# mLSTM stage: masks, first scores, norm and transposes of each head moved among the sums of another head

## The diff under test

VectorE adds the masks of head h+1 after the third sum of head h. TensorE makes scores 0 and 1 of head h+1 after sums 6 and 7 of head h. The statistics of a head are taken directly after its sums; its square root is taken by ScalarE in the next head, after the spread copies; its reciprocal, scaling and gating stand on VectorE after the second sum of the next head; its transposes stand on TensorE after the fifth. The transposes have a PSUM tile of their own (`turn`), for which the two spread tiles become one.

```diff
@@ -1437,11 +1437,12 @@
     weight = [st.sb(f"weight{r}", [P, SEQ + P]) for r in range(W_RING)]
     h_sum = st.sb("h_sum", [P, TILES, ML_HEADS, ML_DIM])
     dens = [st.sb(f"den{r}", [P, 2]) for r in range(2)]
-    stats = st.sb("stats", [P, TILES, ML_HEADS, 6])
-    mean_var = st.sb("mean_var", [P, TILES, ML_HEADS, 2])
+    stats = st.sb("stats", [P, TILES, 6])
+    mean_var = st.sb("mean_var", [P, TILES, 2])
     rstd = st.sb("rstd", [P, 2, TILES, ML_HEADS])
     score = [st.ps(f"score{r}", [P, SEQ]) for r in range(2)]
-    spread_ps = [st.ps(f"spread{r}", [P, WIDTH]) for r in range(2)]
+    spread_ps = st.ps("spread", [P, WIDTH])
+    turn_ps = st.ps("turn", [P, 4, ML_DIM])
     h_ps = [st.ps(f"h{r}", [P, 2, ML_DIM + 1]) for r in range(2)]
     names = "spread spread_copied masked weighed scored applied summed h_read std rooted gated turned y_copied chain normed".split()
     s = {n: st.sem(n) for n in names}
@@ -1456,8 +1457,8 @@
                 for i in range(4):
                     d, half = i // 2, i % 2
                     n = 4 * h + i
-                    at_least(pe, s["spread_copied"], n - 1)
-                    nc.tensor.matmul(spread_ps[n % 2][:, :], pick[:, h, :], run_max[d][:, half * WIDTH:(half + 1) * WIDTH],
+                    at_least(pe, s["spread_copied"], n)
+                    nc.tensor.matmul(spread_ps[:, :], pick[:, h, :], run_max[d][:, half * WIDTH:(half + 1) * WIDTH],
                                      start=True, stop=True).then_inc(s["spread"], 1)
 
             def scores(h, i):
@@ -1480,32 +1481,56 @@
                 last.then_inc(s["summed"], 1)
 
             spread(0)
+            def turn(h):
+
+                for half in range(2):
+                    n = 2 * h + half
+                    pe.wait_ge(s["gated"], n + 1)
+                    at_least(pe, s["y_copied"], n)
+                    for t in range(4 * half, 4 * half + 4):
+                        last = nc.tensor.transpose(turn_ps[:, t % 4, :], h_sum[:, t, h, :], ident[:, :])
+                    last.then_inc(s["turned"], 1)
+
+            scores(0, 0)
+            scores(0, 1)
             for h in range(ML_HEADS):
-                for i in range(TILES):
+                for i in range(2, TILES):
                     scores(h, i)
                 if h + 1 < ML_HEADS:
                     spread(h + 1)
                 pe.wait_ge(s["applied"], (h + 1) * TILES)
                 for j in range(TILES):
                     sums(h, j)
-            for t in range(TILES):
-                pe.wait_ge(s["gated"], t + 1)
-                at_least(pe, s["y_copied"], t - 1)
-                for h in range(ML_HEADS):
-                    last = nc.tensor.transpose(score[t % 2][:, h * P:(h + 1) * P], h_sum[:, t, h, :], ident[:, :])
-                last.then_inc(s["turned"], 1)
+                    if j >= TILES - 2 and h + 1 < ML_HEADS:
+                        scores(h + 1, j - TILES + 2)
+                    if j == TILES // 2 and h >= 1:
+                        turn(h - 1)
+            turn(ML_HEADS - 1)
 
         @block.scalar
         def _(act):
-            for h in range(ML_HEADS):
-                if h >= 1:
-                    act.wait_ge(s["weighed"], TILES * h)
-                    act.wait_ge(s["masked"], 2 * h)
+            def take_head(h):
+
+                act.wait_ge(s["std"], h + 1)
+                nc.scalar.activation(rstd[:, 1, :, h], rstd[:, 0, :, h], ACT.Sqrt).then_inc(s["rooted"], 1)
+                for half in range(2):
+                    act.wait_ge(s["turned"], 2 * h + half + 1)
+                    nc.scalar.activation(y_t[:, ML_HEADS + h, half * WIDTH:(half + 1) * WIDTH],
+                                         turn_ps[:, :, :].rearrange("p t e -> p (t e)"), ACT.Copy,
+                                         scale=norm_g[:, h:h + 1]).then_inc(s["y_copied"], 1)
+
+            def take_spread(h):
+
+                at_least(act, s["weighed"], TILES * h)
+                at_least(act, s["masked"], 2 * h)
                 for i in range(4):
                     n = 4 * h + i
                     act.wait_ge(s["spread"], n + 1)
-                    nc.scalar.activation(max_b[i // 2][:, (i % 2) * WIDTH:(i % 2 + 1) * WIDTH], spread_ps[n % 2][:, :],
+                    nc.scalar.activation(max_b[i // 2][:, (i % 2) * WIDTH:(i % 2 + 1) * WIDTH], spread_ps[:, :],
                                          ACT.Copy).then_inc(s["spread_copied"], 1)
+
+            take_spread(0)
+            for h in range(ML_HEADS):
                 act.wait_ge(s["spread_copied"], 4 * h + 4)
                 act.wait_ge(s["masked"], 2 * h + 2)
                 for i in range(TILES):
@@ -1520,26 +1545,50 @@
                     nc.scalar.activation(w[:, i * P:(i + 1) * P], max_diag[0][:, i, :], ACT.Exp, bias=u[0], scale=-1.0)
                     nc.scalar.activation(w[:, SEQ:SEQ + P], max_diag[1][:, i, :], ACT.Exp, bias=u[1],
                                          scale=-1.0).then_inc(s["weighed"], 1)
-            act.wait_ge(s["std"], 1)
-            nc.scalar.activation(rstd[:, 1, :, :], rstd[:, 0, :, :], ACT.Sqrt).then_inc(s["rooted"], 1)
-            for t in range(TILES):
-                act.wait_ge(s["turned"], t + 1)
-                for h in range(ML_HEADS):
-                    last = nc.scalar.activation(y_t[:, ML_HEADS + h, t * P:(t + 1) * P], score[t % 2][:, h * P:(h + 1) * P],
-                                                ACT.Copy, scale=norm_g[:, h:h + 1])
-                last.then_inc(s["y_copied"], 1)
+                if h + 1 < ML_HEADS:
+                    take_spread(h + 1)
+                if h >= 1:
+                    take_head(h - 1)
+            take_head(ML_HEADS - 1)
 
         @block.vector
         def _(dve):
             v = nc.vector
             chain = Chain(dve, s["chain"])
-            for h in range(ML_HEADS):
+            def mask_head(h):
+
                 for d in range(2):
                     dve.wait_ge(s["spread_copied"], 4 * h + 2 * d + 2)
                     if h >= 1:
                         dve.wait_ge(s["weighed"], TILES * h)
                     v.tensor_tensor(max_diag[d][:, :, :], max_b[d][:, :].rearrange("p (t j) -> p t j", j=P),
                                     mask[:, d, :].unsqueeze(1).to_broadcast([P, TILES, P]), ALU.add).then_inc(s["masked"], 1)
+
+            def spread_of(h):
+
+                for j in range(TILES):
+                    last = v.bn_stats(stats[:, j, :], h_sum[:, j, h, :])
+                chain.step(last)
+                for j in range(TILES):
+                    last = v.bn_aggr(mean_var[:, j, :], stats[:, j, :])
+                chain.step(last)
+                v.tensor_scalar(rstd[:, 0, :, h], mean_var[:, :, 1], LN_EPS, None, ALU.add).then_inc(s["std"], 1)
+
+            def gate_head(h):
+
+                dve.wait_ge(s["rooted"], h + 1)
+                chain.step(v.reciprocal(rstd[:, 0, :, h], rstd[:, 1, :, h]))
+                for half in range(2):
+                    for j in range(4 * half, 4 * half + 4):
+                        last = v.tensor_scalar(h_sum[:, j, h, :], h_sum[:, j, h, :], mean_var[:, j, 0:1], rstd[:, 0, j, h:h + 1],
+                                               ALU.subtract, ALU.mult)
+                    chain.step(last)
+                    rows = slice(4 * half, 4 * half + 4)
+                    v.tensor_tensor(h_sum[:, rows, h, :], h_sum[:, rows, h, :], ml["o"][:, rows, h * ML_DIM:(h + 1) * ML_DIM],
+                                    ALU.mult).then_inc(s["gated"], 1)
+
+            mask_head(0)
+            for h in range(ML_HEADS):
                 for i in range(TILES):
                     n = h * TILES + i
                     dve.wait_ge(s["scored"], n + 1)
@@ -1561,26 +1610,13 @@
                     chain.step(v.tensor_scalar(h_sum[:, j, h, :], bank[:, 0, 0:ML_DIM], den[:, 0:1], None, ALU.mult))
                     v.scalar_tensor_tensor(h_sum[:, j, h, :], bank[:, 1, 0:ML_DIM], den[:, 1:2], h_sum[:, j, h, :],
                                            ALU.mult, ALU.add).then_inc(s["h_read"], 1)
+                    if j == 1 and h >= 1:
+                        gate_head(h - 1)
+                    if j == 2 and h + 1 < ML_HEADS:
+                        mask_head(h + 1)
                 dve.wait_ge(s["h_read"], (h + 1) * TILES)
-
-            for j in range(TILES):
-                for h in range(ML_HEADS):
-                    last = v.bn_stats(stats[:, j, h, :], h_sum[:, j, h, :])
-            chain.step(last)
-            for j in range(TILES):
-                for h in range(ML_HEADS):
-                    last = v.bn_aggr(mean_var[:, j, h, :], stats[:, j, h, :])
-            chain.step(last)
-            v.tensor_scalar(rstd[:, 0, :, :], mean_var[:, :, :, 1], LN_EPS, None, ALU.add).then_inc(s["std"], 1)
-            dve.wait_ge(s["rooted"], 1)
-            chain.step(v.reciprocal(rstd[:, 0, :, :], rstd[:, 1, :, :]))
-            for j in range(TILES):
```

(8 more changed lines are left out.)

## What the kernel has to compute

```python
s = jnp.einsum('bhjd,bhld->bhjl', qj, kj) * jnp.exp(dmat - m_row[..., None])
num = w_inter[..., None] * jnp.einsum('bhjd,bhde->bhje', qj, C) + jnp.einsum('bhjl,bhle->bhje', s, vj)
den = w_inter * jnp.einsum('bhjd,bhd->bhj', qj, n) + s.sum(-1)
h = num / jnp.maximum(jnp.abs(den), jnp.exp(-m_row))[..., None]
...
h = (h_fw + h_bw).transpose(0, 2, 1, 3)
h = head_layer_norm(h, norm_g) * jax.nn.sigmoid(ml_o.astype(jnp.float32))
```

## Where the time went without the edit

| what | value |
|---|---|
| time, median of 3 runs (lowest to highest) | 3886.88 us (3883.87 to 3890.72) |
| the profiled execution: its own time | 3890.68 us |
| its span in the profile | 3888.9 us |
| mean granted TensorE clock, share of full | 0.925 |
| busy over the whole span: TensorE, VectorE, ScalarE | 88%, 64%, 19% |
| one copy of spread maxima (L1507, 128x512), x16 | 597 ns |
| one `both` (L1550, 128x1024), x32 | 1214 ns |
| TensorE busy from 682 to 707 us (sums of head 0) | 25.0 us, granted clock 0.86 |
| TensorE busy from 830 to 858 us (tail of the stage) | 8.9 us, granted clock 0.52 |

### One profiled run, no edit

One profiled execution on the slowest core, in us unless ns is written; L12 is line 12 of the kernel. 1 busy time (PEld: TensorE's weight loads), 2 busy tenths in 40 slices (PEclk: granted clock), 3 DMA queues, 4 the chain that ended last, 5 costly groups with the idle time before them and its releaser, 6 DMA issues. The chain is left out here.

```text
span 3888.9 us, 37654 instructions
## 1 busy us (share of the span) xinstructions
PE 3403.0 (88%) x12149; PEld 2009.3 (52%) x12149; DVE 2497.4 (64%) x5241; ACT 743.5 (19%) x1673; POOL 1488.5 (38%) x1296
## 2 busy tenths in 40 slices
PE   8999896959997648889778956599999999999995
PEld 3544464646666525555455545455555555555552
DVE  3210485552114499999999769676676767666677
ACT  0010474322102111212122257500000000000000
POOL 0000000000000156676666625365555555555554
PEclk9899997879998879999899977699999999999997
DMA  3010000021112668888888868999999999999995
GB/s 113 22 44 22 2 1 1 1 67 42 49 38 87 218 233 298 322 313 292 296 310 309 304 204 286 335 387 390 398 389 389 397 389 396 389 395 389 389 396 226
DMA packets 375445, 926.36 MB, mean 238 GB/s; under 512 B 29701, under 2 KB 163589, under 8 KB 375305
## 3 DMA queue, kind: packets, MB, share of 16 engines
q0 software_dynamic: 184320, 671.17, 46.0%
q1 hardware_dynamic: 190984, 253.43, 18.7%
HBM read 890.94 MB, written 33.55 MB: 238 GB/s over the span
## 5 line engine op out<-in xcount | busy, mean ns | idle before, releaser
L653 PE MATMUL experts_h_ps<-all_mix_t,experts_g_build 128*128 128x384 f32 x2048 | 683.5, 487 | 22.7 <-DMA experts_g_build<-gates_by_expert 22.7
L661 PE MATMUL experts_y_ps<-experts_g_build,experts_weighed_e 128*128 128x512 f32 x1536 | 680.2, 592 | 0.1
L164 POOL DMA_INDIRECT route_u_rows<-in_u,route_expert x256 | 303.3, 1185 | 840.7 <-DVE route_expert L322 709.1
L215 PE MATMUL route_y_ps<-route_v_rows,route_diag 128*128 128x512 f32 x1024 | 482.7, 630 | 118.5 <-DMA route_v_rows<-in_v,route_expert 118.5
L590 POOL DMA_INDIRECT experts_u_rows<-in_u,experts_expert_now x384 | 431.3, 1123 | 400.2 <-DVE experts_dots L773 286.4
L590 POOL DMA_INDIRECT experts_v_rows<-in_v,experts_expert_now x384 | 451.7, 1176 | 315.6 <-DVE experts_acc L782 215.1
L773 DVE CUSTOM_DVE_ANT_0 experts_u_rows<-experts_u_rows,experts_x_mid 128x1024 f32<-128x1024 f32 x384 | 467.0, 1223 | 150.0 <-DMA experts_u_rows<-in_u,experts_expert_now 146.3
L653 PEld LDWEIGHTS experts_h_ps<-all_mix_t,experts_g_build 128*128 128x128 f32 x2048 | 390.1, 191 | 322.6 <-issue 62.3
L782 DVE SCALAR_TENSOR_TENSOR experts_acc<-experts_v_rows,experts_weight,experts_acc 128x1024 f32<-128x1024 f32 x384 | 492.8, 1283 | 33.5 <-DMA experts_v_rows<-in_v,experts_expert_now 21.1
L661 PEld LDWEIGHTS experts_y_ps<-experts_g_build,experts_weighed_e 128*128 128x128 f32 x1536 | 291.8, 190 | 340.7 <-issue 306.1
L215 PEld LDWEIGHTS route_y_ps<-route_v_rows,route_diag 128*128 128x128 f32 x1024 | 204.5, 204 | 366.2 <-issue 366.0
(11 more groups left out here) (244 smaller groups left out, 3848.0 us busy)
## 6 DMA issues: line engine op xcount, KB each, us to landing
experts_g_build<-in_u_t SPq DMA_DIRECT2D x128, 512.0 KB, 7.2
experts_g_build<-in_v SPq DMA_DIRECT2D x128, 512.0 KB, 9.7
gates_by_expert<-experts_g_build SPq DMA_DIRECT2D x6, 4096.0 KB, 30.5
experts_g_build<-gates_by_expert SPq DMA_DIRECT2D x64, 384.0 KB, 8.3
proj_w<-in_w_in SPq DMA_DIRECT2D x6, 2048.0 KB, 7.5
merge_w_raw<-in_w_in SPq DMA_DIRECT2D x16, 512.0 KB, 5.8
route_w_q<-in_w_q SPq DMA_DIRECT2D x8, 1024.0 KB, 12.8
experts_u_rows<-in_u,experts_expert_now POOLq DMA_INDIRECT x384, 9.2
```

The costliest lines, as they stand in the source:

```text
L164: nc.gpsimd.indirect_dma_start(rows[:, :], None, table, bass.IndirectOffsetOnAxis(ap=routes["expert"][:, t, at:at + 1], axis=0)).then_inc( ...
L215: last = nc.tensor.matmul(y_ps[c][:, :], diag[:, s % DIAG_RING, :], v_rows[(n * TOPK + s) % V_RING][:, c * HALF:(c + 1) * HALF], start=(n ...
L653: last = nc.tensor.matmul(h_ps[e % 2][:, 0:N_DENSE], u_e(e, k), x1t[:, k, DENSE_START:SEQ], start=(k == 0), stop=(k == KT - 1))
L661: last = nc.tensor.matmul(y_ps[t][c][:, :], weighed_e[e % 2][:, t * P:(t + 1) * P], v_e(e, c), start=False, stop=final)
```

## Timing with the edit

New time over old: 1.0036, so close to no change.

The changed kernel took 3900.32 us (median of 5 runs, 3895.6 to 3904.05) against 3890.72 us (5 runs, 3883.87 to 3892.7). The medians stand 9.6 us apart. The measured ratio of the runs is 1.0036, with a 95% interval of 1.0024 to 1.0048, that is 9 to 19 us slower, about 14 us in the middle. The profiled executions have spans of 3902.3 and 3888.9 us.

What follows compares the result with a forecast made beforehand. The stage was taken as bound by TensorE and VectorE in turn: 17.4 + 7 - 17 = about 7.5 us slower, called 8 us with possible clock loss, so 3895 us, range 3881 to 3908.

Steps and rivals of the forecast that it cites:

- One spread tile: Spreads of four heads: matmul and copy alternate, at least 5.9 us instead of 3.87 us a head; 7 us slower.
- No gain at the boundary of heads: Between heads: statistics and a product, plus a score put ahead, again take 5.6 us before the third score; no gain.
- VectorE's added work stops TensorE in the sums: In the sums: scaling, gating, masks and transposes delay each head's sixth sum by 1.1 to 5.7 us; 17.4 us slower.
- The shorter tail: Behind the last division: only one head's work remains, about 9 us; saves 17 us.
- The way to the other side: In the sums: VectorE catches up during scores and transposes, stops 1 or 2 us a head; 3876 us, faster 0.17.

## Review

### Why the prediction came out as it did

The prediction said 3895 us, 8 us slower, in a range of 3881 to 3908. The kernel took 3900 us, 9.6 us above the median of the kernel before, and about 14 us slower by the ratio (1.0036, 1.0024 to 1.0048). The direction and the range held; one term of the sum was off by more than a factor of two. The total came closer than that term, in part by luck: inside the mLSTM stage the traces have 17.3 us of loss, and 1.8 us that the products gave back and 3.9 us by which the rest of the program was shorter in this pair of profiles stood in no term.

**The main cause of the loss is the spread tile, of which only one was left to make room for the transposes.** In the traces it is 16.2 us, where the stage lost 17.3 us in all and the tail's gain and the other losses nearly cancel. With two tiles again and all else of the change kept, the kernel took 3885.97 us, ratio 0.9996 (0.9987 to 1.0006). One tile in the kernel before, and nothing else, made it 17 us slower: 3906.61 us, ratio 1.0045 (1.0027 to 1.0063).

- **One spread tile: 7 us by the prediction, 16.2 us in the traces (3.2 at the stage's start, 13.1 behind the last products of three heads).** This is the term that was mis-sized. The prediction let matmul and copy alternate and put the four spreads of a head at 5.9 us at least instead of 3.87 us. It took that base from head 3, where the granted clock was 1.00 and the spreads were fastest; the other three sets took 4.94 to 7.16 us. It left the clock out of this term and allowed only 0.5 us for it in the sum. With one tile the four took 9.1 to 10.3 us, 3.1 to 5.3 us more in each head where 1.5 to 2.1 us were forecast. At full clock the second spread started 1.89 us after the first (1.12 us of matmuls, 0.77 us of waiting), so by an estimate from this row four spreads take 3 x 1.89 + 1.12 = 6.8 us even there. Where the clock was low, the third and fourth took 2.07 us each, with 0.69 us of waiting ahead of each.
- **How much of that term is waiting and how much is clock.** At the stage's start the clock was 0.50 of full in both kernels, and taking turns cost 3.1 us; at full clock the estimate gives 6.8 - 3.9 = 2.9 us. So the turns themselves come to about 3 us a head, 12 us of the 16.2 us, at either level; that is an estimate. The other 4 us go with a longer time at the lower level: from last product to first division it took 11.5 us at a clock of 0.55 in all three heads, which is about 10 us at the lower level, where two tiles took 7.9, 7.6 and 5.9 us at 0.57, 0.57 and 0.75, about 7, 7 and 3 us of it at the lower level. That the waits of 0.69 us keep the clock down longer was not isolated: two tiles, with no idle time of TensorE in the stretch, had 0.57 as well. The Trainium skill, TensorE: Matmul & The Clock Gate, "A second HAM failure mode: psum-queue depth-cycling", tells of micro-idles between groups of matmuls with which the clock swings. The rows with one tile show such waits beside a low clock, but the rows with two tiles show the low clock without them, so the trace agrees only in part.
- **No gain at the boundary of heads: right.** The prediction weighed statistics and a product (3.9 us) and a score put ahead (1.7 us) against 5.6 us of masks, weights and product. After, the third score starts 3.98 us after the last division (767.82 to 771.80), plus 1.7 us: 5.7 us. TensorE idles 3.62 us there, as long as before (3.60 us).
- **VectorE's added work stops TensorE in the sums: right in its mechanism, its cost 2.6 us too small.** VectorE had 0.68 us to spare in each tile of 2.0 us; scaling and gating (3.7 us) and masks (2.35 us) don't fit. The sixth sum was to start 1.1, 5.3, 5.3 and 5.7 us later in heads 0 to 3, 17.4 us in all; counted from the first sum's start it came 0.7, 5.6, 6.1 and 4.6 us later, 17.0 us in all. Sums and boundaries together lost 20.0 us, and 1.8 us came back in the products. Most of the difference lies in heads 1 and 2, where the clock in the sums was 0.86 after and 0.98 to 0.99 before: the first part of the sixth sum took 2.79 us there, 1.50 us before.
- **The shorter tail gives back 17 us: right.** 25.9 us before, 8.8 us after.
- **The way to the other side** was that VectorE would catch up while TensorE makes scores and transposes. It didn't: TensorE waited 2.37 us for a division and 0.87 us for a copy in each of heads 1 to 3.
- **The parts of the change, each alone.** Masks and first scores ahead, with two spread tiles, made the kernel faster: 3879.15 us, ratio 0.9978 (0.9968 to 0.9987). Norm and transposes among the next head's sums, with two tiles, made it slower: 3899.49 us, ratio 1.0025 (1.0013 to 1.0037); the tail gave 17.1 us, the sums took 15.6 and the boundaries 9.9. Inside the stage the two add up to -13.3 + 9.1 = -4.2 us, and both together measured -2.0 us. So the loss is the one tile; without it the rest of the change moves the time by nothing that can be measured, because its good half pays for the other.

### What to carry to other kernels

Before a PSUM tile is taken for new work, price the ring that it came from: a ring of two made into one turns "the longer of matmul and copy" into their sum, at every use, and at whatever clock TensorE has there. Here that made 9.1 to 10.3 us of 3.9 to 7.2 us, four times. Take the base from every head and not from the fastest. Work moved to an engine that "idles" was here hidden up to that engine's slack per step times the depth of the ring between it and its partner: 2 x 0.68 = 1.4 us. Of scaling and gating in one piece, 3.7 us, that leaves 2.3 us, and TensorE waited 2.37 us; of the masks, 2.35 us, it leaves 1.0 us, and TensorE waited 0.90 us in head 0. When a change holds several moves, measure each alone: the gain may be in one of them only.

### What the runs showed that I had not expected

- Closing a gap was worth more than its length. With masks and scores ahead alone, TensorE's stop between heads fell from 3.60 to 1.16 us, and the products behind it ran at a granted clock of 1.00 in 13.6 us for a head, where they had taken 15.1 to 16.6 us (a clock of 0.89 and 0.79). Beside the 3.7 us net that sums and boundaries gave, another 6.2 us came from the products and 3.4 us from the gaps behind them.
- Work put into the closed gap opened it again. In the changed kernel with two spread tiles the statistics stand there (2.5 us between last division and next product), TensorE idled 3.6 us again, and the products of heads 1 and 3 were back at 15.3 and 16.4 us, while those of head 2 stayed at 13.6 us. So a stop of 3.6 us is not followed by the lower clock every time.
- The square root needs another table of ScalarE than the exponentials. Put between two heads, it brings a table load of 1.28 us ahead of the next exponential: on the path where the masks come late, with norm and transposes moved alone, and hidden in the sums where they come early, as in the changed kernel.
